# Routing the first two PEER heads from unnormalised queries, and a new order of the first u and v row requests

## The chip, the cores and the metric

The kernel runs on one core of one Trainium2 chip. The metric is device time in microseconds (us), the median of several executions. The core has TensorE (PE, matrix products; PEld is its weight load), VectorE (DVE), ScalarE (ACT), GpSimd (POOL) and SyncE (SP), each with its own instruction stream, and 16 DMA engines that all queues share.

## The reference

One layer of a decoder for 256 prompt tokens and 32 sample tokens (8 sequences of 4), width 1024. Everything before the PEER block (adaLN, short convolution, indexed sparse attention, output projection) is untouched by the change. What matters is the last sub-layer:

```
h = _modulate(_rmsnorm(x, norm2_w), shift2, scale2)        # h = x * rstd * w*(1+scale2) + shift2
q = (hb @ w_q).reshape(128, 8 heads, 2, 128)               # 16 query groups of 128 columns
s = einsum('thpd,phkd->thpk', q, sub_keys)                 # 128 scores for each of 16 (head, side)
s1, i1 = top_k(s[:, :, 0], 16); s2, i2 = top_k(s[:, :, 1], 16)
top_s, top_pos = top_k(all 256 sums s1 + s2, 16)           # 16 experts for each head
act = gelu(einsum('thkd,td->thk', u_tab[e], hb))           # e: 128 experts for each token
y = einsum('thk,thkd->td', softmax(top_s) * act, v_tab[e])
```

Each token so gathers 128 rows of u_tab and 128 rows of v_tab, of 1024 floats each.

## The kernel before

Tokens lie in three tiles: 128, 128 and 32, the last packed four times so that it has 32 rounds. A round is one expert for each token of a tile: 128 + 128 + 32 = 288 rounds (`ROUNDS`, `slots`). Round i needs one u row for each of 128 partitions (an indirect DMA of 128 x 4 KB = 512 KB, issued by GpSimd in `ask_u`) and one v row of the same size (`ask_v`). VectorE multiplies a landed u row with the token's h and sums it (`dot(i)`, one custom instruction). ScalarE makes a diagonal matrix of the weight of round j, and TensorE adds diag x v row into PSUM, as two 512-column products of two instructions each (L942 and L944).

u rows have `NU` = 10 buffers: `ask_u(i)` waits for dot i-10. v rows have `NV` = 13 buffers: `ask_v(j)` waits for TensorE's use of v row j-13. The buffers share memory with weights. u rows 6 to 9 lie where the first query weights lie, so `ask_u(6)` waits for query groups j = 0 to 3. v rows 0 to 3 are free at once, v rows 4 to 7 wait for the third query weights (groups j = 8 to 11), v rows 8 to 11 for the fourth (j = 12 to 15), v row 12 for the second (`v_wring`, `last_in`, `released`).

GpSimd issues everything in one order: `ask_u(i)` for i = 0, 1, 2, ..., and after it all v rows up to i - lag, where lag = min(18, 12 + i // 4) (and shorter at the end). So v row 0 follows u row 15, v row 4 follows u row 21 and v row 8 follows u row 26. A wait in this order holds all later requests.

The indices come from routing, in units of heads (`units`): unit 0 is head 0 of tile 0, unit 1 is head 1, unit 2 is heads 2 and 3, and so on. Unit 0 gives rounds 0 to 15, unit 1 rounds 16 to 31, unit 2 rounds 32 to 63. `route(n)` on VectorE waits for the scores of the unit and takes the top 16 in 16 steps (a generator); the last step signals `routed`, for which `ask_u` waits at the first round of a unit. Before the change unit 0 is routed alone, and unit 1 in between the dots (three steps after each dot from dot 4). Unit 2 follows, two steps after each dot.

Ahead of routing stands the end of the output projection. Per block j of 128 channels VectorE adds the residual and forms x * w(1+scale2) into `hT`, ScalarE squares x, VectorE adds the squares. TensorE sums the last squares over partitions (L838, L512), ScalarE takes the square root (L1117, `deviation`), VectorE inverts it, scales and shifts all eight blocks of the first 128 tokens (L1709, L1712), and TensorE makes query groups 0 and 1 of these tokens (L871), then turns h back to token rows for the dots (`turn_h2`, L863), and makes the scores of unit 0 (`score_unit`, L856), which ScalarE copies out (L1285). The other 160 tokens are scaled by VectorE (L1715, L1718) and shifted by ScalarE (L1312), and TensorE makes all 16 query groups (L885), with the scores of units 1, 2 and 3 after groups 4, 8 and 12 and of unit 4 after group 15. Only then does its loop over the v rows begin. ScalarE takes exp and gelu of the first eight rounds after copying group 8 (L1293, L1301); VectorE's `weigh(0)`, after dot 11, waits for that. `weigh(c)` of later chunks waits for the gelu of chunk c, which ScalarE reaches only when TensorE's loop has come far enough; in that loop rounds 6, 8, ..., 34 carry other work of TensorE (`late`), which ScalarE copies out six rounds later (L1338, L1285, L1341).

Of the kernel before, what the change touches and what calls it, by code (L numbers as in the profile page):

```python
# [16 lines left out]
P = 128  # L17
D = 1024
DC = D // P
# [121 lines left out]
def layer_program(nc, x_prompt, x_sample, cache_k, cache_v, cache_kidx, state_conv, page_table, c_prompt, c_sample,  # L141
# [4 lines left out]
    with ExitStack() as ctx:  # L146
# [11 lines left out]
        LAG, NEAR, LAST_NEAR = 18, 8, 8  # L158
# [73 lines left out]
        ssb = r5[:, 16 * TOK:16 * TOK + 36 * P].rearrange("p (j k) -> p j k", k=P)  # L232
        oflat = oT[:, :, :].rearrange("p g t -> p (g t)")
# [73 lines left out]
        wrow = sb("wrow", [P, 2])  # L307
        wsel = sb("wsel", [P, 2, NSM])
# [31 lines left out]
        h2_ready, h_scaled, h_rest = sem("h2_ready"), sem("h_scaled"), sem("h_rest")  # L340
        v_landed = sem("v_landed")
# [93 lines left out]
        SCORE_AFTER = [4, 8, 12]  # L435
# [20 lines left out]
        turn_bank = {}  # L456
        score_row = (32, 0, 0)
# [4 lines left out]
        def _(pe):  # L462
# [380 lines left out]
            turn_sub(SUB_ORDER[2])  # L843
            pe.wait_ge(sd_ready, 2)
            turn_sub(SUB_ORDER[3])

            def score_unit(n):

                t, h, nh = units[n]
                if n == 0:  # L850
                    pe.wait_ge(subT_ready, 4)
                pe.wait_ge(qp_ready, 2 if n == 0 else 2 + 2 * (h + nh))
# [7 lines left out]
            def turn_h2(t):  # L860
                pe.wait_ge(h_ready, 2 * DC + 2 if t else 2 * DC)
# [4 lines left out]
            first = weights(pe, group("peerq"))  # L866
            for j in range(2):
                b = A.open(pe)
                for k in range(DC):
                    pe.wait_ge(h_ready, DC + k + 1)  # L870
                    mm = pe.matmul(b[:, 0:P], first[:, k, j * P:(j + 1) * P], hT[:, k, 0:P], start=(k == 0), stop=(k == DC - 1))  # L871
                A.close(mm)
            pe.wait_ge(d_free, V.n)
            turn_h2(0)
            score_unit(0)
            pe.wait_ge(h_ready, 2 * DC + 1)
            for j in range(16):
# [3 lines left out]
                b, begin = A.open(pe), P if j < 2 else 0  # L881
# [7 lines left out]
                if j in SCORE_AFTER:  # L889
                    score_unit(SCORE_AFTER.index(j) + 1)  # L890
# [119 lines left out]
        def _(pool):  # L1010
# [40 lines left out]
            def ask_u(i):  # L1051
# [4 lines left out]
                if i == 6:  # L1056
# [16 lines left out]

# [833 lines left out]
```

## Time and profile before

| | us |
|---|---|
| median of 3 executions | 1228.26 (1227.72 to 1230.64) |
| the profiled execution: device time | 1234.57 |
| its span, first to last instruction | 1232.8 |
| TensorE busy in it | 1019.1 (83%) |
| VectorE busy | 717.7 (58%) |
| GpSimd busy | 577.2 (47%) |
| ScalarE busy | 242.8 (20%) |

All times of rows count from the span's start. The profiled execution is 6.3 us longer than the median; a difference that is worked out in it is carried over to the median as it is. GpSimd's busy time is nearly all the issue of the 576 indirect DMAs.

### The profile page before, as it was taken

How to read it: one execution, taken by the hardware profiler on the slowest of the kernel's cores; microseconds unless marked ns; L12 is line 12 of the kernel's file. 1: busy time of each engine (PE TensorE's matmuls, PEld its weight loads, DVE VectorE, ACT ScalarE, POOL GpSimd, SP SyncE). 2: the span in 40 equal slices, each digit the busy share in tenths (PEclk: the TensorE clock that was granted, in tenths of full speed). 3: DMA queues.
4: the chain of work that ended last, by engine and by line, in shares of the span. 5: the costliest groups of instructions: out<-in, count | busy, mean ns of one | idle time of the engine just before them, and what ended most of it. 6: DMA issues, size and time to landing. Idle time of an engine off the chain costs nothing.

```text
span 1232.8 us, 10816 instructions
## 1 busy us (share of the span) xinstructions
PE 1019.1 (83%) x3381; PEld 528.2 (43%) x3381; DVE 717.7 (58%) x1775; ACT 242.8 (20%) x590; POOL 577.2 (47%) x618
## 2 busy tenths in 40 slices
PE   7989989999999899697758877586787777677889
PEld 3447766766777654342223322132233222222333
DVE  2277475887556866447657466474548565442263
ACT  2112222214211223221111112021011111112111
POOL 0200001011004476566757666666766666675663
PEclk9999889999999899799969878888988888797989
DMA  9950435786566799989989999999999999999996
GB/s 322 349 202 7 142 103 178 264 291 172 172 227 248 272 365 355 340 321 358 410 332 397 354 356 370 392 335 393 394 357 360 364 354 371 372 397 345 389 361 236
DMA packets 123403, 379.89 MB, mean 308 GB/s; under 512 B 11612, under 2 KB 21080, under 8 KB 123348
## 3 DMA queue, kind: packets, MB, share of 16 engines
q0 software_dynamic: 86208, 312.92, 67.4%
q1 hardware_dynamic: 36966, 66.19, 15.6%
q8 instruction: 28, 0.46, 0.2%
q14 instruction: 27, 0.22, 0.0%
q10 hardware_dynamic: 174, 0.11, 0.0%
HBM read 377.59 MB, written 1.59 MB: 308 GB/s over the span
## 4 chain that ended last, share of the span: by engine, by line
PE 52%; issue 15%; POOL 13%; DVE 7%; DMA 7%; another core or an unknown queue 3%; ACT 1%; SPq 0%; DVEq 0%; ACTq 0%; POOLq 0%
PE twoD L942 12%; PE twoD L944 11%; PE twoA L573 7%; POOL big L1071 6%; POOL big L1060 5%; PE twoA L885 5%; DMA big<-peer_v,oT 4%; PE twoD L827 3%; PE twoA L551 2%; PE twoA L496 1%; DMA big<-w_in 1%; PE twoD L815 1%; PE twoA L727 1%; DVE big L1835 1%
## 5 line engine op out<-in xcount | busy, mean ns | idle before, releaser
L1071 POOL DMA_INDIRECT big<-peer_v,oT x266 | 254.6, 957 | 165.5 <-remote 81.0
L1060 POOL DMA_INDIRECT big<-peer_u,oT x230 | 216.8, 943 | 193.3 <-DVEq L1793 109.4
L1835 DVE CUSTOM_DVE_ANT_0 big<-big,twoA 128x1024 f32<-128x1024 f32 x128 | 153.1, 1216 | 70.0 <-DMA big<-peer_u,oT 50.9
L1835 DVE CUSTOM_DVE_ANT_0 big<-big,twoD 128x1024 f32<-128x1024 f32 x102 | 122.2, 1214 | 39.4 <-DMA big<-peer_u,oT 14.3
L942 PE MATMUL twoD<-big 128*128 128x512 f32 x176 | 99.8, 643 | 29.7 <-issue 16.4
L1814 DVE TENSOR_TENSOR oT<-oT,zall 128x8 f32<-128x8 f32 (+2 forms) x40 | 6.6, 166 | 191.7 <-issue 137.6
L573 PE MATMUL twoA<-hT,big 128*128 128x288 f32 x448 | 117.6, 420 | 0.0
L944 PE MATMUL twoD<-big 128*128 128x512 f32 x176 | 97.5, 632 | 18.7 <-issue 18.5
L573 PEld LDWEIGHTS twoA<-hT,big 128*128 128x128 f32 x448 | 86.2, 196 | 28.8 <-issue 5.9
L942 PE MATMUL twoD<-big,modT 128*128 128x512 f32 x130 | 80.4, 694 | 18.1 <-issue 15.7
L944 PE MATMUL twoD<-big,modT 128*128 128x512 f32 x130 | 75.2, 657 | 8.7 <-issue 8.5
L944 PE MATMUL twoD<-big,cT 128*128 128x512 f32 x86 | 54.0, 700 | 26.6 <-issue 26.6
L942 PE MATMUL twoD<-big,cT 128*128 128x512 f32 x86 | 54.1, 697 | 22.7 <-issue 20.7
L942 PEld LDWEIGHTS twoD<-big 128*128 128x128 f32 x176 | 31.9, 198 | 86.7 <-issue 51.4
L1060 POOL DMA_INDIRECT r<-peer_u,oT x58 | 55.3, 954 | 21.3 <-issue 16.2
L1354 ACT ACTIVATE modT<-ctab,oT 128x128 f32<-128x128 f32 x71 | 26.7, 396 | 191.0 <-remote 88.8
L944 PEld LDWEIGHTS twoD<-big 128*128 128x128 f32 x176 | 34.8, 199 | 65.4 <-issue 65.4
L942 PE MATMUL twoD<-big,rstd 128*128 128x512 f32 x90 | 51.7, 652 | 7.0 <-issue 3.5
L1354 ACT ACTIVATE big<-ctab,oT 128x128 f32<-128x128 f32 x96 | 34.7, 395 | 105.0 <-remote 47.3
L942 PEld LDWEIGHTS twoD<-big,modT 128*128 128x128 f32 x130 | 26.8, 214 | 62.3 <-issue 53.6
L944 PE MATMUL twoD<-big,rstd 128*128 128x512 f32 x90 | 49.5, 632 | 3.7 <-issue 3.7
L885 PE MATMUL twoA<-hT,big 128*128 128x288 f32 (+1 forms) x192 | 47.1, 405 | 2.8 <-issue 2.7
(377 smaller groups left out, 1484.0 us busy)
## 6 DMA issues: line engine op xcount, KB each, us to landing
big<-w_ada SPq DMA_DIRECT2D x12, 2048.0 KB, 8.3
big<-w_in SPq DMA_DIRECT2D x5, 2048.0 KB, 14.2
big<-w_in SPq DMA_DIRECT2D x9, 1024.0 KB, 7.5
big<-peer_w_q SPq DMA_DIRECT2D x3, 2048.0 KB, 8.3
big<-peer_v,oT POOLq DMA_INDIRECT x266
big<-w_out SPq DMA_DIRECT2D x2, 2048.0 KB, 11.7
big<-peer_u,oT POOLq DMA_INDIRECT x230
big<-w_conv_out SPq DMA_DIRECT2D x1, 2048.0 KB
```

What stands on the lines that cost most here:

```text
L496: mm = pe.matmul(b[32 * q:32 * q + 32, :], cT[:, k, :], w[:, k, :], start=(k < 4), stop=(k >= 4), skip_group_check=True)
L551: mm = pe.matmul(b[:, 0:width], hT[:, k, COLS[t]:COLS[t] + P], w[:, k, :], start=(k == 0), stop=(k == DC - 1))
L573: mm = pe.matmul(b[:, 0:TOK], w[:, k, j * P:(j + 1) * P], hT[:, k, 0:TOK], start=(k == 0), stop=(k == DC - 1))
L727: mm = pe.matmul(b[:, 0:TOK], slot[0][:, k, j * P:(j + 1) * P], aT[:, k, 0:TOK], start=(k == 0), stop=(k == 3))
L827: mm = pe.matmul(b[:, 0:TOK], w[:, k, (j % 4) * P:(j % 4 + 1) * P], mixT[:, k, :], start=(k == 0), stop=(k == DC - 1))
L885: mm = pe.matmul(b[:, begin:TOK], w[:, k, (j % 4) * P:(j % 4 + 1) * P], hT[:, k, begin:TOK], start=(k == 0), stop=(k == DC - 1))
L942: pe.matmul(acc[0][:, :], diag[j % NDG], row[:, 0:512], start=(s == 0), stop=(s == SLOTS[t] - 1), skip_group_check=True)
L944: mm = pe.matmul(acc[1][:, :], diag[j % NDG], row[:, 512:D], start=(s == 0), stop=(s == SLOTS[t] - 1), skip_group_check=True)
L1060: pool.indirect_dma_start(urows[i % NU], None, peer_u, bass.IndirectOffsetOnAxis(ap=eidx[:, t, s:s + 1], axis=0)).then_inc(u_in[i % NU], 16)
L1071: pool.indirect_dma_start(vrows[j % NV], None, peer_v, bass.IndirectOffsetOnAxis(ap=eidx[:, t, s:s + 1], axis=0)).then_inc(v_in[j % NV], 16)
L1354: act.activation(diag[j % NDG], ident, ACT.Copy, scale=dots[:, t, s:s + 1]).then_inc(diag_ready, 1)
L1835: dve.tensor_tensor_reduce(out=urows[i % NU], in0=urows[i % NU], in1=h2tok[t][:, :], scale=1.0, scalar=0.0, op0=ALU.mult, op1=ALU.add, acc ...
```

## The change

Six edits:

1. The products of query groups 0 to 3 for the first 128 tokens use a copy of x * w(1+scale2) that is neither scaled by rstd nor shifted (`hraw`), with the shift vector as a 129th column. The product of that column is the shift's share of the query. VectorE multiplies the product by rstd and adds that share (`scale_first`). Groups 0 and 1 run ahead of the last square sum's step, k = 0 to 6 before it and k = 7 after it; groups 2 and 3 after the scores of unit 0.
2. The scaling of the other 160 tokens, their samples' shift and the scaling of the first 128 tokens move from VectorE to three GpSimd instructions, which stand ahead of its first `ask_u`; the first tokens' shift moves to ScalarE, beside the other.
3. The turning of sub-keys (`turn_sub`) is spread around the scores of unit 0.
4. Unit 1 is scored from groups 2 and 3, ahead of groups j = 2 to 15 of the main loop, and is routed in full before dot 0. Unit 2 then takes two steps after each dot from dot 13.
5. Two v rows are asked for ahead of u row 6.
6. The lag is 17 for i < 21, 19 for i < 27, 21 for i < 31 and 18 from there. So v row 2 follows u row 19, v row 4 follows u row 23 and v row 8 follows u row 29.

```
-        LAG, NEAR, LAST_NEAR = 18, 8, 8
+        LAG, LAST_NEAR = 18, 8
+        EARLY_LAG = ((21, 17), (27, 19), (31, 21))
+        FREE_U, FREE_V = 6, 2
...
-        SCORE_AFTER = [4, 8, 12]
+        SCORE_AFTER = [8, 12]
...
+            first = weights(pe, group("peerq"))
+            pair = [A.open(pe) for _ in range(2)]
+            first_query.append((pair, A.n))
+            for k in range(DC):
+                if k == DC - 1:
+                    square_sum(DC - 1, 1)
+                pe.wait_ge(hraw_ready, k + 2)
+                for j in range(2):
+                    mm = pe.matmul(pair[j][:, 0:P + 1], first[:, k, j * P:(j + 1) * P], hraw[:, k, :], start=(k == 0), stop=(k == DC - 1))
+            A.close(mm, 2)
             pe.wait_ge(sub_landed, 16)
             turn_sub(SUB_ORDER[0])
-            square_sum(DC - 1, 1)
+            pe.wait_ge(sd_ready, 2)
             turn_sub(SUB_ORDER[1])
...
+            score_unit(0)
+            turn_sub(SUB_ORDER[2])
+            turn_sub(SUB_ORDER[3])
...
+            pe.wait_ge(sample_shifted, 1)
             for j in range(16):
...
+                if j == 2:
+                    pe.wait_ge(d_free, V.n)
+                    turn_h2(0)
+                    score_unit(1)
+                b, begin = A.open(pe), P if j < 4 else 0
...
+            pool.wait_ge(inverse_ready, 1)
+            pool.tensor_tensor(hT[:, :, P:TOK], hT[:, :, P:TOK], rstd[:, P:TOK].unsqueeze(1).broadcast_to([P, DC, TOK - P]),
+                               ALU.mult).then_inc(h_scaled, 1)
+            pool.wait_ge(h_scaled, 1)
+            pool.tensor_tensor(hs, hs, modT[:, 24:24 + DC, 1:9].unsqueeze(3).broadcast_to([P, DC, NB, NS]),
+                               ALU.add).then_inc(sample_shifted, 1)
+            pool.tensor_tensor(hT[:, :, 0:P], hraw[:, :, 0:P], rstd[:, 0:P].unsqueeze(1).broadcast_to([P, DC, P]),
+                               ALU.mult).then_inc(h_first_scaled, 1)
...
             for i in range(ROUNDS):
+                if i == FREE_U:
+                    while asked < FREE_V:
+                        ask_v(asked)
+                        asked += 1
                 ask_u(i)
-                lag = min(LAG, NEAR + 4 + i // 4, LAST_NEAR + (ROUNDS - 1 - i) // 2)
+                lag = min(next((n for end, n in EARLY_LAG if i < end), LAG), LAST_NEAR + (ROUNDS - 1 - i) // 2)
...
+            def scale_first(n):
+
+                pair, full = first_query[2 * n]
+                dve.wait_ge(a_full, full)
+                for j in range(2):
+                    L.tell(tt(qpT[:, 2 * n + j, 0:P], pair[j][:, 0:P], rstd[:, 0:P], ALU.mult), wait=False)
+                    L.tell(cp(qshift[:, 2 * n + j:2 * n + j + 1], pair[j][:, P:P + 1]), wait=False)
+                L.done_but(0)
+                for j in range(2):
+                    q = qpT[:, 2 * n + j, 0:P]
+                    L.tell(ts(q, q, qshift[:, 2 * n + j:2 * n + j + 1], None, ALU.add), q_first, wait=False)
+
+            scale_first(0)
+            L.tell(dve.reciprocal(rstd[:, P:TOK], rstd[:, P:TOK]), inverse_ready, wait=False)
...
             for _ in route(0):
                 pass
+            scale_first(1)
...
-            found, router = 1, route(1)
+            for _ in route(1):
+                pass
+            found, router = 2, route(2)
...
-                for _ in range((0 if i < 4 else 3) if found == 1 else 2 if near <= 26 else (1 if found > 2 and near < 44 else 0)):
+                for _ in range(2 if near <= (19 if found == 2 else 26) else (1 if found > 2 and near < 44 else 0)):
```

## Rows read from the trace of the kernel before

**Rows 1.** Windows: busy (x instructions) of PE, PEld, DVE, ACT, POOL; clock, DMA share, GB/s

```profile
381.40:440.00 58.60, 54.16 (x222) 41.69 (x220) 45.62 (x147) 12.49 (x23) 34.19 (x35) 0.94 0.83 300
440.00:1200.00 760.00, 584.10 (x1220) 233.29 (x1219) 423.79 (x1047) 135.03 (x352) 501.41 (x529) 0.87 0.96 366
```

**Rows 2.** Timeline of GpSimd: row requests, with the idle time before each and its releaser

```profile
381.39 0.94 POOL L1060 DMA_INDIRECT big<-peer_u,oT  x1 [98.77 <-DVEq L1793]
...
401.26 0.94 POOL L1071 DMA_INDIRECT big<-peer_v,oT  x1 [0.30 <-issue]
412.83 0.94 POOL L1060 DMA_INDIRECT big<-peer_u,oT  x1 [10.63 <-DVEq L1793]
...
426.35 0.94 POOL L1071 DMA_INDIRECT big<-peer_v,oT  x1 [2.20 <-remote]
...
440.54 0.94 POOL L1071 DMA_INDIRECT big<-peer_v,oT  x1 [2.34 <-PE twoA L885]
```

**Rows 3.** Timeline, all engines, from the last square sum to the first routing

```profile
360.35 0.65 PE L838 MATMUL twoA<-r,ones 128*128 128x288 f32 x2
...
361.95 0.75 PE L512 MATMUL twoA<-r,ones 128*128 128x288 f32 x2 [0.52 <-ACT r L1267]
...
363.27 0.95 DVE L1706 RECIPROCAL rstd<-rstd 128x128 f32<-128x128 f32 x1 [1.31 <-ACT rstd L1117]
...
368.14 0.28 ACT L1306 ACTIVATE r<-twoA 128x128 f32<-128x128 f32 x1 [2.84 <-PE twoA L871]
...
369.93 0.28 ACT L1306 ACTIVATE r<-twoA 128x128 f32<-128x128 f32 x1 [1.51 <-PE twoA L871]
370.32 1.28 ACT L1312 ACTIVATE hT<-hT,modT 128x128 f32<-128x128 f32 x4
...
371.50 0.36 ACT L1285 ACTIVATE r<-twoA 128x256 f32<-128x256 f32 x1
371.97 0.49 DVE L1726 MAX8 zall<-r 128x8 f32<-128x128 f32 x2 [0.91 <-ACT r L1285]
```

**Rows 4.** VectorE's groups from 363 to 381 us, by shape: busy us, mean ns

```profile
L1715 DVE TENSOR_TENSOR hT<-hT,rstd 128x160 f32<-128x160 f32 x8 | 2.0, 319 | 0.0
L1713 DVE RECIPROCAL rstd<-rstd 128x160 f32<-128x160 f32 x1 | 1.1, 1143 | 0.0
L1718 DVE TENSOR_TENSOR hT<-hT,modT 128x256 f32<-128x256 f32 x1 | 0.4, 425 | 0.0
```

**Rows 5.** Timeline of GpSimd from 0 to 5 us: its largest elementwise instruction

```profile
2.38 0.56 POOL L1014 MEMSET qkbuf<- 128x512 f32 x1
```

**Rows 6.** Timeline of TensorE the last three query groups and the loop's first product

```profile
428.46 11.81 PE L885 MATMUL twoA<-hT,big 128*128 128x288 f32 x48
...
443.22 1.10 PE L942 MATMUL twoD<-big 128*128 128x512 f32 x2 [1.30 <-ACT big L1354]
```

**Rows 7.** TensorE's waits from 396 to 408 us, and the windows around its clock's fall

```profile
PE twoA L885 <- issue: 4.4, 3, 1.7
...
401.00:406.00 5.00, 2.05 (x4) 0.97 (x4) 2.14 (x6) 0.41 (x1) 0.94 (x1) 0.72 1.02 406
406.00:412.00 6.00, 6.00 (x22) 4.56 (x21) 5.90 (x20) 0.82 (x2) 0.00 (x0) 0.67 0.23 91
```

**Rows 8.** Timeline of VectorE: start and end of the routing of unit 2

```profile
412.87 0.87 DVE L1726 MAX8 zall<-r 128x8 f32<-128x128 f32 x4 [0.37 <-ACT r L1285]
...
437.68 0.18 DVE L1791 TENSOR_TENSOR zall<-zall,gsm 128x32 f32<-128x32 f32 x1
```

**Rows 9.** Timeline of ScalarE: the first gelu, and the first copy of the loop's late work

```profile
415.77 0.21 ACT L1301 ACTIVATE oT<-oT 128x8 f32<-128x8 f32 x1
...
468.94 0.60 ACT L1338 ACTIVATE r<-twoA 128x512 f32<-128x512 f32 x1 [22.36 <-remote]
```

**Rows 10.** Timeline of GpSimd, requests of u rows that waited for a dot

```profile
474.06 0.94 POOL L1060 DMA_INDIRECT big<-peer_u,oT  x1 [1.53 <-DVE oT L1835]
...
523.01 0.94 POOL L1060 DMA_INDIRECT r<-peer_u,oT  x1 [3.92 <-DVE oT L1835]
```

More of the change, by code:

```diff
@@ L864, in turn_h2 @@
                 mm.then_inc(h2_ready, 1)
[L866 to L874, printed above, removed]
-            score_unit(0)
-            pe.wait_ge(h_ready, 2 * DC + 1)
+            score_unit(0)
+            turn_sub(SUB_ORDER[2])
+            turn_sub(SUB_ORDER[3])
+            first_query.append(A.n)
+            pair = [A.open(pe) for _ in range(2)]
+            first_query.append((pair, A.n))
+            for k in range(DC):
+                for j in range(2):
+                    mm = pe.matmul(pair[j][:, 0:P + 1], first[:, k, (2 + j) * P:(3 + j) * P], hraw[:, k, :], start=(k == 0), stop=(k == DC - 1))
+            A.close(mm, 2)
+            pe.wait_ge(sample_shifted, 1)
             for j in range(16):
@@ L1273, in copy_sub @@
                 act.sem_inc(a_free, 1)
-            act.wait_ge(sub_landed, 16)
-            copy_sub(SUB_ORDER[0])
             deviation(1)
-            for q in SUB_ORDER[1:]:
-                copy_sub(q)
+            act.wait_ge(a_full, first_query[0][1])
+            A.n += 2
+            for q in SUB_ORDER[:2]:
+                L.tell(act.activation(subT[:, 4 * q:4 * q + 4, :].rearrange("p j k -> p (j k)"), A.take(act)[:, :], ACT.Copy), subT_ready)
+            act.wait_ge(q_first, 2)
+            act.sem_inc(a_free, 4)
             def copy_scores():
@@ L1307, in copy_query, with shift @@
                 act.sem_inc(a_free, 1)
-            def shift_rest(c):
-                act.wait_ge(h_scaled, c + 1)
-                L.tell(act.activation(hT[:, c, P:SEQ], hT[:, c, P:SEQ], ACT.Identity, bias=modT[:, 24 + c, 0:1]), h_rest, wait=False)
+            def shift(c, a, e, done):
+                L.tell(act.activation(hT[:, c, a:e], hT[:, c, a:e], ACT.Identity, bias=modT[:, 24 + c, 0:1]), done, wait=False)
+            copy_scores()
+            for q in SUB_ORDER[2:]:
+                copy_sub(q)
+            act.wait_ge(h_scaled, 1)
+            for c in range(DC):
+                shift(c, P, SEQ, h_rest)
+            act.wait_ge(h_first_scaled, 1)
+            for c in range(DC):
+                shift(c, 0, P, h_first)
+            A.n += 2
             for j in range(2):
-                copy_query(j, 0, P)
-            for c in range(4):
-                shift_rest(c)
+                L.tell(act.activation(qpT[:, j, P:TOK], A.take(act)[:, P:TOK], ACT.Copy), qp_ready)
+            act.wait_ge(q_first, 4)
+            act.sem_inc(a_free, 4)
             copy_scores()
-            for c in range(4, DC):
-                shift_rest(c)
-            for j in range(16):
-                copy_query(j, P if j < 2 else 0, TOK)
+            for j in range(2, 16):
+                copy_query(j, P if j < 4 else 0, TOK)
                 if j in SCORE_AFTER:
@@ L1706, in _ @@
             L.tell(dve.reciprocal(rstd[:, 0:P], rstd[:, 0:P]))
[L1707 to L1718 removed]
+            def scale_first(n):
[5 more added lines that the diff above has]
+                L.done_but(0)
+                for j in range(2):
+                    q = qpT[:, 2 * n + j, 0:P]
+                    L.tell(ts(q, q, qshift[:, 2 * n + j:2 * n + j + 1], None, ALU.add), q_first, wait=False)
+            scale_first(0)
+            L.tell(dve.reciprocal(rstd[:, P:TOK], rstd[:, P:TOK]), inverse_ready, wait=False)
             def top16(n, values, best, place):
```

46 lines of the change are left out of this document (23 added, 23 removed).

## The prediction

> **What bounds the kernel now.** I read the page's time slices first, then windows, then GpSimd's timeline, and last the chain of work ahead of the first routing. From 440 to 1200 us the 16 DMA engines are busy 96% of the time at 366 GB/s, while TensorE has 584 of 760 us [rows 1]. The requests there alternate between u and v rows, 512 KB each (524288 bytes), so a row costs 524288 / 366e9 = 1.43 us of DMA. 576 rows at that price are 824 us, two thirds of the kernel. So it ends when the rows have come: any row asked for sooner, at a time when the DMA engines would have idled, is worth 1.43 us, if nothing later takes it back.
>
> The place to win is before 440 us. From 381.4 to 440 the share is 0.83 at 300 GB/s, and GpSimd issues 35 rows [rows 1]. Its timeline names four waits [rows 2]: for the first routing (381.39), for unit 1 (10.63 us at 412.83), and for the third and fourth query weights ahead of v row 4 (2.20 us) and v row 8 (2.34 us at 440.54). The last one matters most. TensorE's groups end at 440.27, then v row 8 may be asked for, and at 443.22 its loop over v rows starts [rows 6]. What was issued by then is 27 u rows (0 to 26) and 8 v rows (0 to 7): 35.
>
> **The change, part by part.** *Start of the routing.* Before, the last square sum starts at 361.95 and ends at 362.70, the reciprocal starts at 363.27, the copy of group 1 ends at 370.21, scores and their copy let the first top-16 start at 371.97 [rows 3]. After, the raw products may start when L838 is over, at 361.0. Group 1 took 16 instructions in 369.93 - 368.14 = 1.79 us, 0.112 each [rows 3]. k = 0 to 6 of two groups are 28 of them, 3.1 us, to 364.1; the square sum is thus 2.2 us late and ends at 364.9, square root 0.57 more, reciprocal 365.4 to 366.4. `scale_first(0)` is four short reads and two shifts; bounds are 0.2 and 0.3 us each, 1.2 to 1.8, and I take 1.2 as such instructions overlap. Scores and copy 1.4. The first top-16 starts at about 369.0, 3.0 us earlier (2.4 with the upper bound). The first request moves from 381.39 to 378.4.
>
> *GpSimd's three instructions.* They stand ahead of the first request and process 1280, 256 and 1024 elements in each partition, after the second reciprocal (1.14 us), so from 367.6 + 1.1 = 368.7. The trace has no such operation on GpSimd. Lower bound, VectorE's own rows: 1.97 + 0.42 + 1.97 x 1024/1280 = 4.0 us [rows 4]. Upper bound, GpSimd's memset, 0.56 us for 512 elements [rows 5], three times over for two reads and a write: 2560 x 3 x 0.56/512 = 8.4 us. I take the middle, 6.2. What hides it is the first routing: it ends at 377.6, and the first request would follow at 378.4, but GpSimd is free by 374.9 (377.1 at the upper bound). TensorE needs their result earlier: ScalarE shifts eight blocks (2 x 1.28 us, [rows 3]), then `turn_h2` takes about 1.0 us, 368.7 + 6.2 + 3.6 = 378.5. The scores of unit 1 stand behind it and wait for `scale_first(1)` anyway, until 377.6 + 1.2 = 378.8. So the three are free up to 6.5 us; at 8.4 they make TensorE 1.9 us late.
>
> The Trainium skill (SBUF — State Buffer, "SBUF: two separate sides") speaks against this part: a GpSimd instruction and a VectorE one with two SBUF inputs exclude each other for a whole instruction. No row here shows both at once, so the sum doesn't use it; it is a rival below. The GPSIMD Engine Reference of the Trainium skill (section 3.1) measures 4497 ns for 2048 fp32 elements with two inputs, which would give 5.6 us for the three, an estimate by that page, and the same sum.
>
> *TensorE up to its loop.* A group of 288 columns takes 11.81 / 3 = 3.9 us [rows 6], one of 160 columns 3.9 x 160/288 = 2.2. Before, from the first scores (about 371.1): 2 x 2.2 + 3 x 3.9 + 0.6 for unit 1 = 387.8 for the end of group 4. After: 378.8 + 0.6 + 2 x 2.2 + 3.9 = 387.7. The second pair of raw groups (32 instructions, 3.6 us) and the sub-keys run in the time before 378.8. From group 5 on both are the same. So 440.3 doesn't move: nothing gained or lost. The saved start of 3 us ends here.
>
> *Requests.* Free issues follow each other after 0.94 + 0.30 = 1.24 us [rows 2]. After: 22 u rows and v rows 0 to 3 are 26 requests, 378.4 to 410.7, with no wait for unit 1, whose routing is over at about 389. Then u row 22 waits for dot 12, and dot 12 stands behind `weigh(0)`, which waits for the first gelu. It ends at 415.98 [rows 9], tied to TensorE's group 8, so dots 12 and 13 end at 417.8 and 419.0. The 10.63 us wait thus turns into one of about 7 us. v row 4 follows u row 23 and waits for the third weights as before, until 426.35 at the latest [rows 2]. Unit 2's routing with eight dots took 437.86 - 412.87 = 25 us [rows 8]; now it starts at 419 and ends near 442, with dot 19 at about 437. From 426.35 the ten requests from v row 4 to u row 29 are out at 426.35 + 10 x 1.24 = 438.8, the last of them not held by dot 19, and v row 8 waits for 440.3. Count: 30 u + 8 v = 38, against 35. u row 32, the first that needs unit 2, comes at about 450, after its end.
>
> *Sum.* At 440.3 both kernels stand before the same v row 8, with TensorE at the same place, and the new one is three u rows ahead: 3 x 1.43 = 4.3 us. From u row 31 on both lags are 18, so the order is the same. v rows 0 and 1 ahead of u row 6 are worth nothing alone, since no v row is used before 443.22, and cost u row 6 nothing: dots start only at 389. The profiled execution of 1234.57 would be 1230.3; the same difference on the median is 1228.26 - 4.3 = 1224.0. A difference under 0.3% (3.7 us) can't be told from none, so this forecast is hardly above that.
>
> **Rivals.**
>
> A. *The lead is given back in the loop.* It is in u rows only. Dots are held by `weigh(c)`, weighing by ScalarE's gelu, and that by TensorE's position. The first late copy of ScalarE comes at 468.94 after 22.36 us idle, and u rows 38 and 54 wait for a dot (1.53 and 3.92 us) [rows 9, 10]. A kernel three rows ahead reaches both places 4 us earlier and waits until the same moment. Against it: in such a wait of the longer, profiled execution TensorE and ScalarE idled for "issue" or "remote", and the median lies 6.3 us lower. Price 0 to -0.5: 1228, 1226.5 to 1230.
>
> B. *The port.* If GpSimd's instructions hold VectorE off as that page says, as a mechanism of this kernel: the first routing's copy and sum at its 2.5th us, and later small ones, fall under the three, up to 6.2 us of them. The scores of unit 1 and all of TensorE up to 440.3 come late by what is lost, 1 to 4 us, say 2: 1226.0. The trace can't bear it out or deny it. The page is the SBUF one of the Trainium skill.
>
> C. *TensorE stalls once more before its loop* (the other side). Before, it idles 4.4 us in three waits for "issue" around 402 us [rows 7], while the DMA share is 1.02, and after that idling the granted clock falls from 1.0 to 0.72 and 0.67 (part of the stretch at 1.2 GHz instead of 2.4), which costs 5 x 0.28 + 6 x 0.33 = 3.4 us more. A stall with its clock costs 4.4 + 3.4 = 7.8, some 8 us. The change puts the DMA engines at full load 3 us earlier and 64 more instructions ahead of this place. If that gives two stalls instead of one, 440.3 moves by 8: 1224.0 + 8 = 1232.0. It ends slower than before from 4.3 us of added delay, and by over 0.3% from 8.
>
> D. *The same stall goes away.* For the same reason it may miss the new order: 1224.0 - 8 = 1216.0.
>
> **How the numbers follow.** Chances: forecast 0.40 (own range 1220.5 to 1226), A 0.22, B 0.10, C 0.13, D 0.15. The range leaves out what lies beyond C's and D's centres, about half of each, and takes 1 us of spread below D: 1215 to 1232. Faster by over 0.3%: 0.28 of the forecast's 0.40, all of D, 0.02 of B, 0.45. Slower: most of C, 0.10, and 0.04 of A and 0.02 of B, 0.16. Within 0.3%: the rest, 0.39.
>
> **What would show it.** First top-16 at about 369 and first request near 378.4; three GpSimd instructions of 4 to 8.4 us in all; TensorE's wait ahead of the scores of unit 1 ending near 379; v row 8 as the 39th request, with a wait for TensorE that ends at its group 15, and the first L942 near 443. If L942 starts there but the end doesn't move, A holds: u rows 38 and 54 then wait longer than 1.53 and 3.92 us. The prediction is wrong if the loop starts more than 2 us off 443, or if fewer than 38 rows are out by then because dot 19 is late.

## The result, and the profile after

The changed kernel is slower by a third of a per cent: 1235.65 us against 1231.00 us (medians of 42 runs each), ratio 1.0033, 95% interval 1.0024 to 1.0042 (the two medians alone would give 1.0038). One execution of the changed kernel took 1412.17 us, at a mean granted clock of 0.65, and is left out of the ratio. A second comparison, among the experiments, gave 1.0023 (1.0003 to 1.0043). The forecast was 1224.0 and faster.

The profiled executions don't show this in their end time: span 1230.9 us after, 1232.8 before. Single executions scatter by more than the difference, so the end time is read from the medians and the profile is read for places.

Places need a common start. Executions differ already ahead of the change: the product that opens the last square sums, up to which TensorE's work is the same, starts at 360.35 before (L838, [rows 3]) and at 357.63 after (L845), and between 357.06 and 363.86 in the runs below. So 2.7 us of whatever comes sooner in the profile after isn't the change's doing. "Counted from the last sums" means below: from the start of that product.

The first half of the prediction's steps came true. In TensorE's, GpSimd's and VectorE's timeline of the kernel after (start, duration, instruction, idle time before it and its releaser):

```profile
357.63 0.65 PE L845 MATMUL twoA<-r,ones 128*128 128x288 f32 x2
...
365.79 2.91 POOL L1099 TENSOR_TENSOR hT<-hT,rstd 128x1280 f32<-128x1280 f32 x1 [85.92 <-DVE rstd L1769]
365.96 0.49 DVE L1777 MAX8 zall<-r 128x8 f32<-128x128 f32 x2 [0.26 <-ACT r L1324]
368.78 0.80 POOL L1102 TENSOR_TENSOR hT<-hT,modT 128x256 f32<-128x256 f32 x1
369.54 2.18 POOL L1104 TENSOR_TENSOR hT<-r,rstd 128x1024 f32<-128x1024 f32 x1
...
375.51 1.04 POOL L1083 DMA_INDIRECT big<-peer_u,oT  x1 [3.79 <-DVEq L1846]
376.14 0.68 PE L872 MATMUL twoA<-zall,r 128*128 128x128 f32 x4 [0.73 <-ACTq L1365]
```

Counted from the last sums, the first top-16 starts after 8.33 us (before 11.62, [rows 3]) and the first request is issued after 17.88 us (before 21.04, [rows 2]), so 3.3 and 3.2 us sooner. Every run of either form repeats these four numbers within 0.05 us. GpSimd's three instructions take 2.91 + 0.80 + 2.18 = 5.9 us. Then TensorE's timeline up to its loop, and its wait as the list of waits gives it (total, times, longest):

```profile
381.01 15.68 PE L908 MATMUL twoA<-hT,r 128*128 128x288 f32 x64
396.53 4.12 PE L908 MATMUL twoA<-hT,big 128*128 128x288 f32 x16
413.40 2.05 PE L872 MATMUL twoA<-zall,r 128*128 128x128 f32 x8 [12.75 <-issue]
415.24 16.75 PE L908 MATMUL twoA<-hT,big 128*128 128x288 f32 x64
...
447.50 1.10 PE L965 MATMUL twoD<-big 128*128 128x512 f32 x2 [1.30 <-ACT big L1400]
```

```profile
PE twoA L872 <- issue: 12.7, 1, 12.7
```

TensorE stops for 12.75 us after group 8, where it stopped for 4.4 us in three pieces before [rows 7], and its loop starts at 447.50 instead of 443.22 [rows 6]; counted from the last sums that is 89.9 us instead of 82.9, 7.0 us later. The windows around the stop (busy time and instructions of PE, PEld, DVE, ACT, POOL; then the granted clock, the DMA share and GB/s):

```profile
381.00:401.00 20.00, 19.65 (x82) 15.02 (x80) 18.78 (x43) 1.53 (x4) 13.74 (x16) 1.00 0.99 363
401.00:406.00 5.00, 0.00 (x0) 0.00 (x0) 0.31 (x2) 0.00 (x0) 3.78 (x5) 0.77 1.03 412
406.00:412.00 6.00, 0.00 (x0) 0.00 (x0) 0.00 (x0) 0.00 (x0) 2.70 (x3) 0.50 1.03 410
412.00:417.00 5.00, 3.60 (x12) 3.20 (x13) 0.00 (x0) 2.23 (x4) 0.00 (x0) 0.50 0.39 155
417.00:422.00 5.00, 5.00 (x21) 3.86 (x21) 3.19 (x10) 2.58 (x5) 0.87 (x1) 0.96 0.00 0
```

From 401.3 to 412 no compute engine works, GpSimd alone issues requests, and the granted clock falls to 0.50, TensorE's 1.2 GHz level. When the engines start again, the DMA engines run dry: share 0.39 from 412, 0.00 from 417 to 422. ScalarE's timeline shows who was late, and GpSimd's what went on beside it:

```profile
390.15 0.41 ACT L1345 ACTIVATE r<-twoA 128x288 f32<-128x288 f32 x1 [2.31 <-PE twoA L908]
400.15 0.41 ACT L1345 ACTIVATE r<-twoA 128x288 f32<-128x288 f32 x1 [9.59 <-remote]
412.89 0.94 ACT L1345 ACTIVATE r<-twoA 128x288 f32<-128x288 f32 x2 [12.33 <-remote]
...
468.98 0.60 ACT L1384 ACTIVATE r<-twoA 128x512 f32<-128x512 f32 x1 [18.12 <-remote]
```

```profile
387.24 0.94 POOL L1083 DMA_INDIRECT big<-peer_u,oT  x1 [1.99 <-remote]
...
408.37 0.94 POOL L1083 DMA_INDIRECT big<-peer_u,oT  x1 [0.30 <-issue]
421.13 0.93 POOL L1083 DMA_INDIRECT big<-peer_u,oT  x1 [11.82 <-DVE oT L1888]
...
428.62 0.94 POOL L1094 DMA_INDIRECT big<-peer_v,oT  x1 [5.32 <-PE twoA L908]
...
444.80 0.94 POOL L1094 DMA_INDIRECT big<-peer_v,oT  x1 [3.62 <-PE twoA L908]
```

TensorE ends a query group every 3.9 us and ScalarE should copy it within 1 us. But from 387.24 to 409.31 GpSimd issues 18 requests without a pause. In that time ScalarE gets two copies through, at 390.15 and, after 9.59 us of idling, at 400.15; the next two come at 412.89, 3.6 us after GpSimd's run. In the code the scores of unit 2 (L872) wait for the first of these two, and they start 0.5 us after it did; the list of waits calls this wait "issue". VectorE's dots go on at 1.22 us each until 401.3 and then wait 16.4 us for ScalarE's exp, which stands behind the held copies. Before, GpSimd issued 17 requests from 381.39 to 402.2 and then waited 10.63 us for unit 1 [rows 2]: a gap that the change takes away. So it isn't that the unbroken run got much longer; it ends 9.8 us later, counted from the last sums, and TensorE is released 2.5 us after its end before and 4.1 us after its end now.

v row 8, at 444.80, is the 39th request, as predicted, but 7.0 us late, counted from the last sums. At the loop's start 41 rows are out against 38. Three rows are 4.3 us, so 7.0 us of delay should leave 2.7: counted so, the 50th request is 3.3 us later than before (458.46 against 457.93 in the traces) and the 120th 3.7 us (565.62 against 564.64). That is near the 4.1 us that the ratio makes of the medians.

### The profile page after: what moved, and what is told of

Same layout as the page of the kernel before. It is cut to its first block, busy times and chain, and to the rows that moved or that the text cites. A ratio compares the mean times of both kernels' runs of the same rounds, so it can differ in the third digit from the quotient of the medians.

```text
span 1230.9 us, 10884 instructions
## 1 busy us (share of the span) xinstructions
PE 1012.7 (82%) x3413; PEld 527.2 (43%) x3413; DVE 715.4 (58%) x1771; ACT 243.6 (20%) x596; POOL 582.5 (47%) x621
## 4 chain that ended last, share of the span: by engine, by line
PE 45%; issue 15%; DVE 14%; POOL 11%; DMA 9%; another core or an unknown queue 5%; ACT 2%; SPq 0%; DVEq 0%; ACTq 0%; POOLq 0%
PE twoD L967 9%; PE twoD L965 9%; PE twoA L580 7%; POOL big L1094 6%; DVE big L1888 4%; POOL big L1083 4%; PE twoA L908 4%; DMA big<-peer_v,oT 4%; PE twoD L834 3%; PE twoA L558 2%; PE twoA L503 2%; DMA big<-w_in 1%; PE twoD L822 1%; PE twoA L734 1%
## 5 line engine op out<-in xcount | busy, mean ns | idle before, releaser
L965 PE MATMUL twoD<-big 128*128 128x512 f32 x176 | 105.6, 676 | 35.8 <-issue 23.2
L967 PE MATMUL twoD<-big 128*128 128x512 f32 x176 | 101.5, 655 | 19.1 <-issue 19.0
L965 PE MATMUL twoD<-big,modT 128*128 128x512 f32 x130 | 73.7, 641 | 21.9 <-issue 17.9
L967 PE MATMUL twoD<-big,modT 128*128 128x512 f32 x130 | 73.2, 639 | 13.6 <-issue 13.6
L965 PEld LDWEIGHTS twoD<-big 128*128 128x128 f32 x176 | 34.4, 210 | 100.2 <-issue 65.5
L965 PE MATMUL twoD<-big,cT 128*128 128x512 f32 x86 | 53.4, 690 | 19.5 <-issue 17.9
L967 PEld LDWEIGHTS twoD<-big 128*128 128x128 f32 x176 | 36.7, 208 | 69.5 <-issue 69.5
L967 PE MATMUL twoD<-big,cT 128*128 128x512 f32 x86 | 51.8, 684 | 6.3 <-issue 6.3
L1888 DVE CUSTOM_DVE_ANT_0 r<-r,twoA 128x1024 f32<-128x1024 f32 x32 | 38.5, 1216 | 15.4 <-DMA r<-peer_u,oT 6.8
```

The costliest lines, as they stand in the source:

```text
L965: pe.matmul(acc[0][:, :], diag[j % NDG], row[:, 0:512], start=(s == 0), stop=(s == SLOTS[t] - 1), skip_group_check=True)
L967: mm = pe.matmul(acc[1][:, :], diag[j % NDG], row[:, 512:D], start=(s == 0), stop=(s == SLOTS[t] - 1), skip_group_check=True)
L1888: dve.tensor_tensor_reduce(out=urows[i % NU], in0=urows[i % NU], in1=h2tok[t][:, :], scale=1.0, scalar=0.0, op0=ALU.mult, op1=ALU.add, acc ...
```

## The experiments

Times are medians of timed executions unless one execution is named. e1 to e4 ran together on one chip (before: 1232.88 us), e5 to e8 together on the same chip later (1226.64), e9 to e12 on a second (1227.57), e13 to e16 on a third (1228.18). Ratios are to the kernel before in the same session. Its median moved from 1232.88 to 1226.64 us between the two sessions on the first chip, so ratios of different sessions aren't compared to within 0.5%. Some expectations speak of the second session as of another chip; it was the same one.

In this table, from one profiled execution of each, the start of TensorE's loop is counted from the last sums, and rows out are the requests issued by then:

| run | ratio | loop starts, us | rows out |
|---|---|---|---|
| before | 1 | 82.9 | 38 |
| after | 1.0033 | 89.9 | 41 |
| e10, after again | 1.0023 | 95.9 | 41 |
| e1, old order | 1.0040 | 89.9 | 38 |
| e2, new order in before | 0.9994 | 86.9 | 42 |
| e3, pause | 0.9897 | 77.6 | 41 |
| e4, long pause | 1.0125 | 78.8 | 21 |
| e6, pause in before | 0.9980 | 76.8 | 38 |
| e7, pause on a dot | 0.9973 | 81.4 | 39 |
| e8, two pauses | 0.9964 | 76.8 | 41 |
| e9, unit 1 in the loop | 0.9992 | 84.0 | 40 |
| e11, pause again | 0.9924 | 76.8 | 41 |
| e12, pause, old order | 0.9930 | 75.0 | 38 |
| e13, busy pause | 0.9938 | 78.1 | 41 |
| e14, spaced requests | 0.9976 | 82.3 | 41 |

**The order of the requests (edits to lag and the two early v rows).** e1 undoes it in the changed kernel, e2 makes it alone in the kernel before.

```
e1: lag = min(LAG, 8 + 4 + i // 4, LAST_NEAR + ...);  FREE_U, FREE_V = 6, 0
e2: the reverse, in the kernel before
```

> The changed kernel with edits 5 and 6 undone: no v row ahead of u row 6, and the lag of before (v rows 0, 4 and 8 behind u rows 15, 21 and 26). Theory 1 (held copies): what costs is that TensorE's loop over v rows starts late, because ScalarE's copies of the query groups are held up while GpSimd asks for rows without a pause; that pause of 10.6 us, the wait for unit 1, is gone here too. So the kernel stays slow: 1.001 to 1.006 of before, and TensorE still stops for 8 us or more between 395 and 415 us in its profile. Theory 2 (order of requests): the later v rows cost the loop its supply. Then the old order gives the loss back: 0.996 to 1.001 of before.

> The kernel before with edits 5 and 6 alone: two v rows ahead of u row 6, lags 17, 19, 21 up to u row 30. The wait for unit 1 after u row 15 stays. Theory 1 (held copies): it is still there as a pause, so TensorE's loop starts near 443 us and the time is that of before, 0.998 to 1.002. Theory 2 (order of requests): 1.002 to 1.005, slower, with the loop's start unchanged.

Measured: e1 1.0040 (1.0025 to 1.0055), a stop of 12.86 us, loop at 446.98. e2 0.9994 (0.9976 to 1.0012), stops of 0.53, 1.73 and 3.09 us and one of 3.92 just ahead of the loop, which starts at 444.74 with 42 rows out in place of 38. So the order doesn't make the long stop, and by itself doesn't move the time beyond the interval; it is the rest of the change that costs. In e1 ScalarE's copies stood still even longer:

```profile
412.35 0.94 ACT L1345 ACTIVATE r<-twoA 128x288 f32<-128x288 f32 x2 [19.40 <-remote]
```

**A pause in GpSimd's run.** e3 lets GpSimd wait, ahead of u row 16, until query group 8 is done; nothing else is changed. e4 is the same wait until group 15.

```
+                if j == 8:  released['hold'] = (a_full, A.n)      # e4: j == 15
...
+                if i == 16: pool.wait_ge(*released['hold'])
                 ask_u(i)
```

> The changed kernel, with GpSimd held ahead of u row 16 until TensorE has done query group 8. That puts a pause in the run of requests after 18 rows, near 397 us. Theory 1 (held copies): ScalarE and TensorE go on during the pause, group 8 ends near 405 instead of 414, the loop starts at 438 to 442 and the time falls below the changed kernel's by 4 to 10 us: 0.994 to 1.000 of before. Theory 3 (the stop in TensorE has to do with where its own instructions are loaded, not with requests): the stop stays as long, 8 us or more, and the pause only costs rows: 1.003 or more.

> The changed kernel, with GpSimd held ahead of u row 16 until TensorE has done all its query groups. 18 rows are out by then instead of 38. If rows asked for ahead of the loop are worth 1.43 us each, as the prediction had it, this costs 20 x 1.43 = 28.6 us less what an earlier loop gives back (some 8 us): 1.013 or more of before. Theory 1 in its strong form (the end follows the start of TensorE's loop, requests ahead of it are worth nothing): the loop starts at 432 to 436 and the time is below before's: 0.990 to 0.997. In between: rows ahead have a part of that worth.

Measured: e3 0.9897 (0.9878 to 0.9915): with a wait of 2.96 us TensorE stops for 0.54 us at this place and for 0.95 us at 433.20, and its loop starts at 435.63. That is sooner, and the gain larger, than was expected. e4 1.0125 (1.0105 to 1.0146): loop at 442.69, but only 21 rows out after a wait of 34.4 us. The two medians (1220.80 and 1249.38) are 28.6 us apart for 20 rows, 1.43 us a row; the loops start 1.3 us apart. Down at this number, rows asked for ahead are worth what the prediction gave them.

e3 was repeated as e11, beside the unchanged kernel (e10), on the second chip.

> The changed kernel as it is, on the chip of the three other runs. The recorded difference of 1.0033 should come again, 1.002 to 1.005, with a stop of TensorE of 12 to 13 us ahead of its loop. If the sizes of the effects depend on the chip, as the earlier pause runs suggest, it lies at 0.999 to 1.002 here.

> The kernel of the pause ahead of u row 16 until query group 8, once more, on one chip with the changed kernel unchanged. The theory of the held copies: 7 to 14 us under the changed kernel on the same chip, ratio to the kernel before 0.988 to 0.996, loop starting at 435 to 438 us. If the first measurement (0.9897) was of its chip alone, 0.997 to 1.000 here.

Measured: e10 1.0023 (1.0003 to 1.0043), e11 0.9924 (0.9904 to 0.9944), which is 12.7 us apart (1230.93 and 1218.19). ScalarE's held copy in e11, which comes just ahead of the pause, GpSimd's wait and the loop's start:

```profile
399.44 0.41 ACT L1349 ACTIVATE r<-twoA 128x288 f32<-128x288 f32 x1 [7.43 <-remote]
```

```profile
402.06 0.94 POOL L1085 DMA_INDIRECT big<-peer_u,oT  x1 [2.55 <-PE twoA L908]
```

```profile
434.71 1.72 PE L967 MATMUL twoD<-big 128*128 128x512 f32 x2 [1.30 <-ACT big L1404]
```

Counted from the last sums, the loop starts 13.1 us sooner with this wait of 2.55 us than in the first profile of the changed kernel.

**The changed kernel profiled again.** In e10's profile the stop has another form, and e16 (one execution) shows the same.

> The changed kernel as it is, for a third profile: TensorE either stops for 12 to 13 us or crawls in steps of 0.7 us for some 20 us between 390 and 414 us, and is back at full speed 2 to 5 us after GpSimd's unbroken run of requests ends, in either form. The loop starts at 447 to 456 us. If neither shows, the theory that the run of requests is the cause is wrong.

In e10's timeline of TensorE (and under it GpSimd's last request of its run):

```profile
400.48 0.64 PE L908 MATMUL twoA<-hT,r 128*128 128x288 f32 x1 [1.25 <-issue]
402.59 0.64 PE L908 MATMUL twoA<-hT,r 128*128 128x288 f32 x1 [1.47 <-issue]
404.68 0.64 PE L908 MATMUL twoA<-hT,r 128*128 128x288 f32 x1 [1.46 <-issue]
...
413.77 5.44 PE L908 MATMUL twoA<-hT,r 128*128 128x288 f32 x11 [0.55 <-issue]
...
455.12 1.10 PE L965 MATMUL twoD<-big 128*128 128x512 f32 x2 [1.30 <-ACT big L1400]
```

```profile
409.14 0.94 POOL L1083 DMA_INDIRECT big<-peer_u,oT  x1 [0.30 <-issue]
```

From 392 to 413.8 TensorE goes in single products or twos and threes, 1.4 to 2.8 us from one to the next, also in the middle of a group, where no product waits for anything in the code. It is back at full pace 3.7 us after the end of GpSimd's last request. The loop starts at 455.12, in e16 at 455.81, both 6.0 us later than with the one long stop, counted from the last sums, and these executions are longer (span 1235.6 and 1235.7, against 1230.9). Which form the timed runs had isn't seen: in the first comparison their median, 1235.65, lies between the device times of the two forms (1232.69 and 1237.5), in e10's session it lies below both (1230.93).

**Unit 1's routing put back beneath the first dots.** e9 undoes only the edit that took GpSimd's wait for unit 1 away.

```
-            for _ in route(1):
-                pass
-            found, router = 2, route(2)
+            found, router = 1, route(1)
```

> The changed kernel with its fourth edit alone undone: unit 1 is routed between the first dots again instead of ahead of them. Theory 1 (the wait for unit 1 gave GpSimd a pause in which ScalarE's held copies came through; without it TensorE stops 12.75 us): GpSimd's run ends at its 16th or 17th request again, near 395 to 399 us, it waits for unit 1 some 8 us or more, TensorE's longest stop before its loop falls from 12.75 us to under 6, and its first loop product starts between 437 and 444 us instead of 447.5; ratio to the kernel before 0.992 to 0.999. Rival (the stop comes from the raw queries, GpSimd's three instructions or the work that they shift, wherever unit 1 is routed): a stop of 10 us or more stays, the loop starts near 447, ratio 1.002 to 1.005.

Measured: 0.9992 (0.9976 to 1.0007). GpSimd waits again, 9.98 us at 410.55, TensorE stops for 0.61, 2.40, 1.70 and 1.46 us, and the loop starts at 444.51. Beside e10 in the same session it is 5.65 us faster (1225.28 and 1230.93): the loss is gone without touching the raw queries or GpSimd's three instructions. Ratio and loop start lie just outside what was expected, and the pause came later, at 400.6 instead of 395 to 399. The gain of e3 isn't there. In e9 18 requests stand ahead of the pause without a break, in e3 eight, a wait of 2.00 us and ten; that this is the reason wasn't tested.

**Is it the load on the DMA engines?** e5 (one execution) moves 1 KB instead of 4 KB for each partition in u rows 0 to 31 and v rows 0 to 9; e15 (one execution) fetches rows for 32 partitions instead of 128 there. Both compute with other data in place of what isn't fetched.

```
e5:  indirect_dma_start(urows[i % NU][:, 0:256], None, peer_u.rearrange("e (a c) -> (e a) c", c=256), ...)
e15: indirect_dma_start(urows[i % NU][0:32, :], None, peer_u, ... ap=eidx[0:32, t, s:s + 1] ...)
```

> The changed kernel, with the requests of u rows 0 to 31 and v rows 0 to 9 moving 1 KB into each partition instead of 4 KB (they read other data, so the outputs differ; the number of requests and descriptors' rows stays). GpSimd issues at the same 1.24 us, the DMA engines are then far from full. Only the stretch up to 450 us is read. If GpSimd's unbroken issuing itself holds ScalarE's copies: a copy of a query group still waits 10 us or more between 390 and 413. If the full DMA queues hold them: each copy follows its group within 1 us, TensorE doesn't stop for 2 us anywhere, and its loop starts at 433 to 436.

> Leaves work out: the requests of u rows 0 to 31 and v rows 0 to 9 fetch rows for 32 of the 128 partitions, so the other partitions compute with other data; all instructions and waits stay. The run with 1 KB of each row moved had the same 12.4 us stop. If the number of rows (descriptors) in a request is what matters, TensorE doesn't stop here for over 3 us and ScalarE's copies aren't held for over 7 us during GpSimd's run. If it is GpSimd's issuing as such, 128 rows or 32, the stop of 10 us or more stays, should GpSimd's instruction take its 0.94 us as before.

Windows of e5, and its scores of unit 2:

```profile
387.00:401.00 14.00, 13.75 (x57) 10.45 (x55) 13.27 (x24) 1.54 (x4) 10.42 (x11) 1.00 0.33 95
401.00:412.00 11.00, 0.00 (x0) 0.00 (x0) 0.00 (x0) 0.00 (x0) 6.63 (x7) 0.64 0.34 95
```

```profile
413.18 2.05 PE L872 MATMUL twoA<-zall,r 128*128 128x128 f32 x8 [12.43 <-issue]
```

The DMA engines move a quarter of the bytes at a third of the share, and TensorE stops for 12.43 us all the same. In e15 it crawls and stops from 402 to 414.72 (the last idle time is 4.88 us), and a copy is held for 15.78 us; GpSimd's instruction takes 0.86 instead of 0.94 us there, so its pace is a little faster, 1.16 us a request. No single stop reaches the 10 us of the expectation, but its stops add up to 11.1 us and its loop starts 90.3 us after the last sums (89.9 in the first profile of the changed kernel). Neither the bytes nor the number of rows in a request make the stop.

**Is it the wait, or that no request is issued?** e13 puts 14 small memsets of GpSimd, each after the one before, where e3 waits. e14 puts three ahead of each of the u rows 8 to 21.

```
+                for _ in range(14 if i == 16 else 0):    # e14: 3 if 8 <= i < 22
+                    pool.wait_ge(pad_set, pads)
+                    pool.memset(pad[:, :], 0.0).then_inc(pad_set, 1)
+                    pads += 1
                 ask_u(i)
```

> The changed kernel with 14 small memsets of GpSimd (128 elements each, each waiting for the one before, on a buffer that nothing reads) ahead of u row 16, some 2.5 to 4 us in all: a pause in the requests without a wait for another engine. If it is the pause in the requests that lets the held work through, TensorE's stops before its loop stay under 3 us, the loop starts at 435 to 441 us, and the ratio to the kernel before is 0.990 to 0.997, as with the wait for query group 8. If GpSimd's instructions as such hold the others, or the wait for group 8 was what mattered because of its place, the stop of 10 us or more stays and the ratio is 1.001 to 1.005.

> The changed kernel with three such memsets ahead of each of the u rows 8 to 21: requests some 1.8 to 2.1 us apart instead of 1.24, without a long pause. If the rate of the requests is what holds TensorE and ScalarE, TensorE doesn't stop for over 3 us and the loop starts before 442 us, ratio 0.990 to 0.999. If an unbroken row of requests does it at whatever rate, the stop only moves and gets longer, since the run of requests is longer by 8 to 12 us: loop at 450 us or later, ratio 1.003 to 1.012.

GpSimd's timeline, first of e13, then of e14:

```profile
400.05 0.94 POOL L1085 DMA_INDIRECT r<-peer_u,oT  x1 [0.31 <-issue]
400.98 3.63 POOL L1119 MEMSET pad<- 128x128 f32 x14
405.13 0.94 POOL L1085 DMA_INDIRECT big<-peer_u,oT  x1 [0.52 <-issue]
```

```profile
396.13 0.94 POOL L1085 DMA_INDIRECT big<-peer_u,oT  x1 [0.15 <-issue]
397.07 0.74 POOL L1119 MEMSET pad<- 128x128 f32 x3
397.97 0.94 POOL L1085 DMA_INDIRECT big<-peer_u,oT  x1 [0.16 <-DVE oT L1895]
```

e13: 0.9938 (0.9915 to 0.9960), loop at 437.58, and ScalarE's held copy comes at 401.70, 0.7 us into the memsets. GpSimd is busy in the pause, so it is the missing requests that help, not idleness. e14: 0.9976 (0.9960 to 0.9991): requests 1.84 us apart instead of 1.24, and in the spaced stretch TensorE doesn't stop at all and no copy is held. The 14 spaced rows cost time, and the closely spaced run after them stops TensorE for 7.03 us at 438.82, so the loop starts at 442.16.

**Variants of the pause.** e6 makes one in the kernel before (ahead of u row 10, until group 6). e7 lets the changed kernel wait for dot 11 instead. e8 adds to e3 a second pause ahead of u row 42. e12 is e3 with the old order of requests.

```
e6:  if i == 10: pool.wait_ge(*released['hold'])     # recorded at j == 6
e7:  if i == 16: pool.wait_ge(u_used, 12)
e8:  e3, and: if i == 42: pool.wait_ge(v_used, 18)
e12: e3 with the two edits of e1
```

> The kernel before, with one more pause: GpSimd waits ahead of u row 10 until TensorE has done query group 6 (about 2 to 3 us near 394). Theory 1 (held copies): the copy that waited 11 us until 399.8 comes at about 396, TensorE's stop of 4.4 us and its clock's fall go away, the loop starts at 435 to 438 instead of 443, and the kernel before gains 4 to 8 us: 0.993 to 0.997. Rival (the gain of the pause in the changed kernel had to do with its raw queries and early second unit): 1.000 to 1.003, a pause that only costs.

> The changed kernel, with the pause at the same place as the good one, ahead of u row 16, but waiting for dot 11 instead of TensorE's group 8; 1.5 to 2 us long. If any pause of GpSimd lets the held copies through: TensorE's stop is under 4 us, the loop starts before 440 and the time is within 4 us of the run with the pause on group 8: 0.990 to 0.994 of before. If it must last until ScalarE has caught up (the 2.96 us of that run): the stop returns in part, 0.995 to 1.002.

> The changed kernel with the pause ahead of u row 16 on group 8, and a second one in the loop: ahead of u row 42 GpSimd waits until TensorE has used v row 17, near 476 us. In the run with one pause the copy of unit 6's scores waited 15.4 us until 486.1, the gelu behind it held the dots, and u row 46 waited 8.07 us for a dot. If held copies cost in the loop too: that copy comes before 480, the 8.07 us shrink below 3, and 1 to 5 us are gained: 0.986 to 0.989 of before. If the loop there is bound otherwise: 0.989 to 0.992.

> The pause kernel with the order of requests of the kernel before (no v row ahead of the seventh u row, lag from 12 upwards). It tells what the new order is worth once TensorE doesn't stop. If three more rows out at the loop's start are worth 1.43 us each, it is 3 to 5 us slower than the pause kernel. If the order is worth nothing by itself, as in the kernel before where it moved the time by under 0.2%, the two agree within 0.2%.

Measured: e6 0.9980 (0.9959 to 1.0000), no stop of TensorE for issue, loop at 433.98 instead of 443.22; e7 0.9973 (0.9952 to 0.9994), a stop of 3.39 us left, loop at 441.74; e8 0.9964 (0.9948 to 0.9980), outside both of its expectations, loop at 436.04; e12 0.9930 (0.9911 to 0.9949) against e11's 0.9924, with 38 rows out at its loop's start instead of 41, and that start 1.7 us sooner, counted from the last sums. In e8 the wait of u row 46 (8.07 us in e3) is gone, as hoped, but no gain is seen from the second pause: the median is 1221.16, e3's was 1220.80, though in another session. The best version of all is e3 (e11): 0.990 and 0.992 on two chips.

e6 stays partly open: its profiled span is 1217.1 us, as short as e12's, while the median of its timed runs is 1222.59 (e12's 1218.78). One execution doesn't tell whether its timed runs miss a part of what the profile shows.

## Why the prediction was wrong

**What bounds the kernel** held in the main: from 440 to 1200 us the DMA engines' share is 0.96 in the kernel after and in e11 too, as before [rows 1]. That any row asked for sooner is worth 1.43 us held at 21 rows out (e4 against e3), but not at 38 (see the sum).

**Start of the routing** was right, also in size. Predicted 3.0 us, measured 3.3 to the first top-16 and 3.2 to the first request, counted from the last sums. The trace's own times (365.96 where 369.0 was predicted, 375.51 where 378.4) look 3 us better than predicted, but this execution was 2.7 us early before the change could act.

**GpSimd's three instructions**: 6.2 us taken, 5.9 measured, hidden as said. The estimate by the GPSIMD Engine Reference of the Trainium skill (section 3.1), 5.6 us, agrees.

**TensorE up to its loop is the step that failed**: "From group 5 on both are the same. So 440.3 doesn't move". v row 8, which waits for this moment, was asked for 7.0 us later than before, counted from the last sums, and 13.0 us later in the other form of the stop (e10). The term carried the old stall of 4.4 us over unchanged, without a cause for it. The runs give one: GpSimd's requests without a pause hold ScalarE's copies and TensorE's instructions. The change took GpSimd's wait for unit 1 out of exactly this place (step "Requests" even says so, and counts it as gain), so that the run of requests ended 9.8 us later, and the stop grew from 4.4 to 12.75 us. e9 (wait put back: stops of 6.2 us in all, the longest 2.40) and e3, e11, e13 (a pause of 2.6 to 4 us: 0.5 to 1.4 us at most in one stop there) show it from both sides.

**Requests**: 38 rows ahead of v row 8 was right. The wait for dot 12 was 11.82 us instead of about 7, since the first gelu came late: it ended at 419.21 (before 415.98), 6.0 us later counted from the last sums, behind the held copies. One wait wasn't in the plan: GpSimd waited 1.99 us ahead of u row 6, until 387.24, although query groups 0 to 3 were done at 381.2; ScalarE's first held copies came at 387.00. What ended it isn't shown.

**The sum, 3 x 1.43 = 4.3 us,** was mis-sized too. With the stop out of the way, e11 has three rows more than e12 at its loop's start, and their medians are 0.6 us apart (1218.19 and 1218.78), inside both intervals. The 50th request is 3.3 us sooner (445.34 against 448.68), the 80th no longer (495.07 against 493.91). So beyond some 38 rows the lead is given back by the 80th request, which is what rival A said. But e11's loop also starts 1.7 us later than e12's, and e2's, with four rows more, 4.0 us later than before's. How much of the lead this later start takes, and how much the waits in the loop, isn't separated.

**Rivals.** C named what happened: a longer stop of TensorE before its loop, its clock with it, 440.3 moved by 8 us (7.0 measured), and a time of 1232.0. The measured ratio on the given median makes 1228.26 x 1.0033 = 1232.3. It was priced as the same stall twice (2 x 4.4 us and the clock at 0.72 and 0.67); it was one of 12.75 us with the clock at 0.50. TensorE came to this place as planned: the scores of unit 1 start at 376.14, which with the 2.7 us is 378.8. That the stop grows because a pause goes away was in no rival; C's ground was load and instruction count, so that its time came out is in part luck. D, the stall gone, is what the pause makes of it: e11's ratio gives 1218.9 where D said 1216.0. B (the port) cost next to nothing. From the first top-16 to the first request the routing took 9.55 us beneath GpSimd's instructions and 9.42 without them. Its CAST took 0.30 us against 0.18, and the sum after it, the one long VectorE instruction there that reads two SBUF inputs, took 0.41 us in both. First after, then before:

```profile
368.44 0.30 DVE L1807 CAST zall<-zall 128x32 f32<-128x32 uint32 x1
368.66 0.41 DVE L1810 TENSOR_TENSOR big<-zall 128x256 f32<-128x256 f32 x1
```

```profile
374.54 0.41 DVE L1757 TENSOR_TENSOR big<-zall 128x256 f32<-128x256 f32 x1
```

The page SBUF — State Buffer of the Trainium skill ("SBUF: two separate sides") has such an instruction and GpSimd's exclude each other. The trace neither bears it out nor denies it: the sum fell in the seam between GpSimd's first instruction (which ended at 368.70) and its second (368.78, 0.80 us long). The bound of 6.2 us was too wide, since few of the routing's instructions read two inputs.

**What stays open** is what in a request holds the other engines. Excluded, each by itself, are the bytes (e5), the rows in a request (e15), GpSimd being busy (e13), and the order (e1). In e10 products crawl that wait for nothing, which looks like instructions that come late. The trace doesn't show it: it has two instruction queues without saying whose they are, and between 389.1 and 437.4 us one (queue 8) has no packet and the other (queue 14) a single one, at 392.4. Whether ScalarE's copies are held by the same thing isn't settled either, nor why 17 requests before cost 4.4 us and 18 after cost 12.75.

## What to carry to other kernels

A wait in a queue of requests can be what lets the other engines go on: before removing one, look at what the other engines do in its gap and what they stopped for ahead of it. A stall marked "issue" in the trace before, with no cause named, isn't a constant: find what it goes with (here GpSimd's unbroken run) and ask what the change does to that. A lead in requests isn't worth its DMA time at every size: here a row was worth 1.43 us between 21 and 41 rows out on the average, and the last three next to nothing. And compare two executions from a place that the change can't have moved.

## What the runs showed of the hardware

- In the changed kernel a run of 18 to 20 indirect DMA requests of GpSimd, some 1.24 us apart, held ScalarE's copies for 9.6 to 19.4 us and TensorE for 12.4 to 12.9 us (after, e1, e5), or made it crawl for some 22 us (e10, e16). In the kernel before, e2 and e9 runs of 17 and 18, which ended 7.6 us or more sooner counted from the last sums, held a copy for 11.0 to 12.6 us, and TensorE's stops added up to 4.4 to 6.2 us. So the length of the run alone doesn't give the size.
- After the last request of such a run ended, TensorE was at pace again within 1.9 (e2) to 5.3 us (e15). Where a pause came after ten requests (e3, e13), the held copy came 2.2 and 0.7 us into it.
- Requests 1.84 us apart (e14) held neither. Ten requests 1.24 us apart ahead of a pause (e3, e11, e13) held ScalarE for 7.4 to 11.0 us, TensorE for no more than 1.4 us at that place. Eight of them held a copy for 7.7 us (until 387.00 in the profile after), TensorE not at all.
- It doesn't hang on the load of the DMA engines: at a share of 0.34 (e5) it is the same as at 1.03. VectorE's dots went on at 1.22 us each while ScalarE's copies were held, until one needed ScalarE's result.
- The same program shows the stop in two forms in different executions: 12.75 us in one piece, or crawling from 392 to 413.8 us with the loop 6.0 us later, counted from the last sums.
- The granted clock fell from 1.00 to 0.50 in TensorE's stop of 12.75 us and was 0.96 over 417 to 422 us, when it had worked again since 413.40.
